# A 128-column matmul at the head of every burst of 64x64 matmuls in a chunked recurrence

**Profile.** One profiled execution on the slowest core, in us unless ns is written; L12 is line 12 of the kernel. 1 busy time (PEld: TensorE's weight loads), 2 busy tenths in 40 slices (PEclk: granted clock), 3 DMA queues, 4 the chain that ended last, 5 costly groups with the idle time before them and its releaser, 6 DMA issues. The chain is left out here.

```text
span 3471.0 us, 44760 instructions
## 1 busy us (share of the span) xinstructions
PE 2602.3 (75%) x17734; PEld 1859.7 (54%) x17734; DVE 2062.2 (59%) x3915; ACT 665.0 (19%) x1422; POOL 1338.2 (39%) x1094
## 2 busy tenths in 40 slices
PE   6878563674886187888856567799999788887777
PEld 5767452562332175777744445578887567322222
DVE  6546989888755878999977987334333544000001
ACT  1122002201111012222322200132323322000001
POOL 0001476687777766777754656100000100000000
PEclk8989785787998597999977788989999888999998
DMA  8617798899999998999988799423342335999997
GB/s 327 208 37 243 256 326 295 311 382 364 363 369 404 379 352 278 367 400 394 400 313 281 254 383 346 171 68 115 112 117 80 110 123 230 407 428 427 429 428 319
DMA packets 391246, 1006.31 MB, mean 290 GB/s; under 512 B 30621, under 2 KB 234755, under 8 KB 375939
## 3 DMA queue, kind: packets, MB, share of 16 engines
q0 software_dynamic: 150912, 549.52, 42.0%
q1 hardware_dynamic: 207808, 405.44, 31.7%
q10 hardware_dynamic: 32323, 48.60, 4.0%
HBM read 971.99 MB, written 31.46 MB: 289 GB/s over the span
## 5 line engine op out<-in xcount | busy, mean ns | idle before, releaser
L1604 POOL DMA_INDIRECT ring<-in_peer_u_dram,index x512 | 681.9, 1332 | 344.6 <-DVE ring L1676 165.0
L1604 POOL DMA_INDIRECT ring<-in_peer_v_dram,index x512 | 608.8, 1189 | 277.8 <-DVE h_rows_b L1682 133.1
L352 PE MATMUL bank<-hT,weights 128*128 128x256 f32 x1984 | 452.8, 393 | 97.6 <-DVEq L149 46.9
L352 PEld LDWEIGHTS bank<-hT,weights 128*128 128x128 f32 x1984 | 391.2, 198 | 158.5 <-issue 91.7
L1997 PE MATMUL bank<-hT,weights 128*128 128x256 f32 x1792 | 422.4, 390 | 3.1 <-DVE weights L2195 3.1
L1997 PEld LDWEIGHTS bank<-hT,weights 128*128 128x128 f32 x1792 | 337.7, 193 | 53.8 <-DVE weights L2195 3.5
L1682 DVE SCALAR_TENSOR_TENSOR h_rows_b<-ring,coef,h_rows_b 128x1024 f32<-128x1024 f32 x238 | 305.2, 1282 | 50.0 <-DMA ring<-in_peer_v_dram,index 31.3
L1676 DVE SCALAR_TENSOR_TENSOR ring<-ring,h_rows_a 128x1024 f32<-128x1024 f32 x256 | 305.1, 1222 | 40.2 <-DMA ring<-in_peer_u_dram,index 37.4
L1676 DVE SCALAR_TENSOR_TENSOR ring<-ring,h_rows_b 128x1024 f32<-128x1024 f32 x256 | 300.4, 1225 | 7.7 <-DMA ring<-in_peer_u_dram,index 7.2
L1695 PE MATMUL bank<-ring,weights 128*128 128x512 f32 x512 | 237.7, 610 | 70.2 <-ACT weights L1717 45.4
L2675 POOL TENSOR_TENSOR sd_inn<-sd_inn,ssd_y 128x1024 f32<-128x1024 f32 x8 | 18.8, 2350 | 595.2 <-ACT sd_inn L2764 595.2
(11 more groups left out here) (563 smaller groups left out, 3991.2 us busy)
## 6 DMA issues: line engine op xcount, KB each, us to landing
weights<-in_w_in_dram SPq DMA_DIRECT2D x112, 512.0 KB, 4.0
weights<-in_w_in_dram SPq DMA_DIRECT2D x54, 1024.0 KB, 11.8
xp_near<-in_w_exp_gate_dram SPq DMA_DIRECT2D x9, 4096.0 KB, 34.4
xp_far<-in_w_exp_up_dram SPq DMA_DIRECT2D x9, 4096.0 KB, 32.8
xp_near<-in_w_exp_up_dram SPq DMA_DIRECT2D x7, 4096.0 KB, 33.9
xp_far<-in_w_exp_gate_dram SPq DMA_DIRECT2D x7, 4096.0 KB, 35.6
xp_far<-in_w_exp_down_dram SPq DMA_DIRECT2D x7, 4096.0 KB, 34.4
xp_near<-in_w_exp_down_dram SPq DMA_DIRECT2D x6, 4096.0 KB, 34.5
```

Of the source, the lines that this page charges most:

```text
L352: ins = pe.matmul(m.ps[b][:, 0:TH], m.weights[:, s, k, c * P:(c + 1) * P], rhs(k), start=(k == 0), stop=(k == k_tiles - 1))
L1604: pool.indirect_dma_start(out=self.ring[:, n % RING, :], out_offset=None, in_=self.tables[table], in_offset=bass.IndirectOffsetOnAxis(ap=s ...
```

**Timings so far.**

- median of 3 runs: 3477.43 us (3472.81 to 3480.12)
- the profiled execution: 3472.81 us, its span 3471.0 us
- granted TensorE clock, mean of the span: 0.866
- TensorE matmuls busy: 2602.3 us (75%)
- VectorE busy: 2062.2 us (59%)
- recurrence of the first half, about: 1395 to 1800 us of the span
- recurrence of the second half, about: 2350 to 2680 us of the span

**Reference program.**

```python
def step(state, inp):
    r_t, w_t, k_t, v_t, kk_t, a_t = inp
    sa = jnp.einsum('bhij,bhj->bhi', state, -kk_t)
    state = (state * w_t[:, :, None, :]
             + sa[..., None] * (kk_t * a_t)[:, :, None, :]
             + v_t[..., None] * k_t[:, :, None, :])
    y_t = jnp.einsum('bhij,bhj->bhi', state, r_t)
    return state, y_t

state0 = jnp.zeros((B_, RWKV_HEADS, RWKV_HEAD, RWKV_HEAD), f32)
_, ys = lax.scan(step, state0, xs)
```

**Modification.**

`heads` gets a further argument, `wide`: 128 columns of the same stationary operand, beginning with the 64 of the first pair. The first matmul of each call now takes 64 partitions of `wide`, 128 columns, as its stationary operand and writes all 128 partitions of the bank's first 64 columns. Where the call has a single term, it takes the place of the 64x64 matmul of the first head; where it has two or three, that matmul follows as before. What it writes to partitions 64 to 127 is written over by the next head's matmul, which starts afresh.

```diff
-        def heads(pe, bank, *terms):
+        def heads(pe, bank, wide, *terms):
@@
                     for n, (lhs, rhs) in enumerate(terms):
                         o, l = bank[q, t * RC:(t + 1) * RC], lhs[q, t, :]
                         rr = rhs[q, t, :] if len(rhs.shape) == 3 else rhs[q, h * RH:(h + 1) * RH]
+                        if t == h == n == 0:
+                            ins = pe.matmul(bank[:, 0:RC], wide[q, :], rr, start=True, stop=True)
+                            if len(terms) == 1:
+                                continue
                         ins = pe.matmul(o, l, rr, start=(n == 0), stop=(n == len(terms) - 1))
@@
                     A, B, K, R_, V = (now(x, c) for x in (alpha, beta, kappa, rho, v))
+                    a2, b2, k2, v2 = (f2(x)[:, c * RC:c * RC + 2 * RC] for x in (alpha, beta, kappa, v))
@@
-                    for b, l, rr in ((0, B, A), (1, A, B), (2, K, A),
-                                         (5, V, m.ident), (6, B, m.ident), (7, K, m.ident)):
-                        heads(pe, m.ps[b], (l, rr)).then_inc(made, 1)
+                    for b, l2, l, rr in ((0, b2, B, A), (1, a2, A, B), (2, k2, K, A),
+                                         (5, v2, V, m.ident), (6, b2, B, m.ident), (7, k2, K, m.ident)):
+                        heads(pe, m.ps[b], l2, (l, rr)).then_inc(made, 1)
@@
-                    heads(pe, m.ps[7], (A, state), (GAK, VT)).then_inc(tail_made, 1)
+                    heads(pe, m.ps[7], a2, (A, state), (GAK, VT)).then_inc(tail_made, 1)
@@
-                        heads(pe, m.ps[0], (NL[:, l - 1], Y)).then_inc(t_made, 1)
+                        heads(pe, m.ps[0], f2(NL[:, l - 1, 0:2]), (NL[:, l - 1], Y)).then_inc(t_made, 1)
@@
-                            heads(pe, m.ps[l], ((B, K)[l - 1], R_)).then_inc(made, 1)
+                            heads(pe, m.ps[l], (b2, k2)[l - 1], ((B, K)[l - 1], R_)).then_inc(made, 1)
@@
-                        heads(pe, m.ps[5], (X, TM)).then_inc(xy_made, 1)
+                        heads(pe, m.ps[5], f2(X[:, 0:2]), (X, TM)).then_inc(xy_made, 1)
                         if l < R_LEVELS - 1:
-                            heads(pe, m.ps[6], (TM, X)).then_inc(xy_made, 1)
+                            heads(pe, m.ps[6], f2(TM[:, 0:2]), (TM, X)).then_inc(xy_made, 1)
@@
-                    heads(pe, m.ps[0], (Y, R)).then_inc(tail_made, 1)
+                    heads(pe, m.ps[0], f2(Y[:, 0:2]), (Y, R)).then_inc(tail_made, 1)
@@
-                    heads(pe, m.ps[1], (state, R_), (U, GRB), (VT, GRK)).then_inc(tail_made, 1)
-                    heads(pe, m.ps[2], (BT, U), (KT_, VT)).then_inc(tail_made, 1)
+                    heads(pe, m.ps[1], f2(state[:, 0:2]), (state, R_), (U, GRB), (VT, GRK)).then_inc(tail_made, 1)
+                    heads(pe, m.ps[2], room[:, 0, RC:3 * RC], (BT, U), (KT_, VT)).then_inc(tail_made, 1)
```

**Predicted.** It took TensorE to bound the second half's recurrence, VectorE and the transfers the first. With 14 us from the second half and nothing from the first, 3477 + 14 = 3491 us, range 3472 to 3510.

**Effect.** Run time went up by 1.8%.

| | before | after |
|---|---|---|
| median | 3478.77 us (3472.81 to 3481.49, 4 runs) | 3539.41 us (3536.32 to 3541.42, 4 runs) |
| ratio | 1 | 1.0178 (95% interval 1.0163 to 1.0194) |
| span of the profiled execution | 3471.0 us | 3546.1 us |
| recurrence of the first half | 384.6 us | 409.1 us |
| recurrence of the second half | 317.4 us | 361.2 us |

The change costs 61 us. A recurrence is measured here from the first to the last start of a 64x64 matmul in the trace. The two together are 68 us longer. (Between the two profiled executions lie 75 us; the first recurrence began 10.5 us later in the one of after, at 1406 us for 1395, with no changed instruction ahead of it. Over the profiled executions of this study that start lay between 1395 and 1414 us, so a few microseconds of a single profile mean nothing.)

What follows compares the result with a forecast made beforehand.

Steps and rivals of the forecast that it cites:

- Where TensorE sets the pace: Second half's recurrence: TensorE busy 321 of 330 us, so what the change adds to it counts almost one for one.
- The direction: Whole kernel: slower, given chance 0.63; within 0.2% had 0.25 and faster 0.12.
- the size of a burst's surcharge: Second half, 104 bursts: 0.06 us each at least, plus 0.13 per new shape step at most; 27 us in all.
- the wide matmul itself: Each burst of the second half: two double-width records cost 2 x 29 ns = 0.06 us more, 6 us over 104 calls.
- The step between shapes: Second half: at most 0.13 us per step, two new steps at 52 calls and one at 52, 20 us more.
- about half of the way between its least and its most: Second half: half-way given as 16 us; 14 taken for the whole kernel.
- The first half hidden behind VectorE and the transfers: First half's recurrence: added TensorE time mostly disappears behind VectorE (338 of 360 us) and DMA (share 1.04); nothing counted.
- The way to a faster kernel: Second half: wide matmul eases the 128x128-to-narrow step, saving 0.13 us at 52 returns, 7 us, for 3470 us; faster 0.12.

**Why the prediction was wrong.**

**The cause of the 61 us.** In each of the 208 bursts of 16 narrow (64x64) matmuls TensorE now changes to the 64x128 shape and back, and runs the wide matmul by itself. Ahead of another burst that makes a burst 1.43 us long where it took 0.94; over all bursts of the second half it is 0.43 us each. With a second 64x64 matmul in place of the wide one the kernel took 3493.2 us, 9.5 over the kernel before on that chip; with two wide ones in each burst it took 3600.3 us where they stood side by side and 3627.9 where they stood apart. In the second half's recurrence a second wide matmul beside the first added 0.22 us to a burst, one standing apart 0.50. So it is not one matmul more, but the change of shape (about 0.28 us to and fro, 0.14 a step) and the wide matmul's lone run (about 0.22 us). With the wide matmuls in the second half alone the kernel took 3524.1 us, 43.5 over before: some 44 of the 61 us come from the second half and some 17 from the first.

**Where TensorE sets the pace: right.** The prediction said that TensorE is the limit in the second half's recurrence, so that what is added to it counts in full. TensorE was busy throughout there before and after, its waits stayed at about 3 us, and the recurrence went from 317.4 to 361.2 us.

**The direction: right; the size of a burst's surcharge: wrong.** For the second half the prediction gave the wide matmul 0.06 us and each new step between shapes at most 0.13, 27 us at the very most, and took 14 for the whole kernel. The second half alone cost 44.
- The term that was mis-sized is the wide matmul itself: 0.22 us for 0.06, over 104 bursts 23 us for the prediction's 7. The 0.06 us came from doubling 29 ns a record. But 29 ns is half of 58: narrow records start 4 to 7 ns apart, two every 58 ns. A matmul over all 128 columns has no partner; two of its records start 160 ns apart, and four in a row 160, 111 and 112. And the narrow matmul whose place it takes ran beside another, so that leaving it out saves nothing.
- The step between shapes was sized well at its upper bound: 0.13 us for 0.14 measured, over the 156 new steps of the second half (two at each of the 52 bursts behind another burst, one at each of the 52 behind a 128x128 matmul) 20 us for 22. The prediction read it where a burst meets a 128x128 matmul, and it carried over to the 64x128 shape. What failed is that the prediction then took about half of the way between its least and its most, as if the steps might cost nothing (half-way between its 7 and 27 is 17, not 16, and no row stands behind the 14). They cost in full: 23 + 22 = 45 us, and 44 were measured.

The Trainium skill, page "TensorEngine Tiling (Array Packing)", section "Tiling Modes", under "Key Properties", says that changing the tiling mode, other than changing the tile within a mode, drains TensorE, and that different tiles can load weights and multiply in parallel. The trace is in line with both: 148 and 202 ns at the changes, pairs every 58 ns within a mode. The page's rule, read beside the diff, puts a drain on both sides of every wide matmul.

**The first half hidden behind VectorE and the transfers: wrong.** The prediction put nothing down for the first half, since VectorE was busy there 338 us of 360 and the DMA engines all of the time. The first half cost 17 us by the medians, 24 in the one profile. VectorE hid some 26 us: TensorE's waits for it fell from 49 to 23 us. The rest was not hidden. By the program the two engines hand each other the product and the sum of every level, and where TensorE's part of a turn became longer than VectorE's, VectorE stood still: its waits for TensorE went from 4 to 31 us, and its busy time over the recurrence stayed at 361. The DMA share fell from 1.04 to 0.99, so the transfers were no floor either. A busy share of 94% did not say how much of TensorE's extra time would fall on its waits.

**The way to a faster kernel: not borne out.** The prediction's strongest rival was that the wide matmul eases the step from the 128x128 shape to the narrow one. A 128x128 stretch of eight records takes 1.92 us to the next start with a wide matmul behind it and 1.93 with a narrow one: nothing was eased.

**Left over.** That the wide matmul's columns are written again by the very next one plays no part: with the wide matmul on the seventh pair the ratio was 1.0195, its interval (1.0161 to 1.0229) holding the 1.0178 of the change, and the 202 ns from the wide matmul to the next narrow one stayed. How the 0.28 us, and the 0.22, divide between emptying the array and loading weights was not tried apart; the weight loads of the wide matmul are recorded at 182 to 186 ns for mostly 129 to 135 of a narrow one at full clock.

**What to carry to other kernels.**

The small matmuls of the upper and lower heads were cheap here because they ran two at a time in one shape; a single matmul of another shape among them costs both ways, here half a microsecond where a narrow matmul took 58 ns. Price such a matmul by counting changes of shape and lone runs, from start times of single records, not from its columns. And where two engines hand work to and fro, a busy share of 94% on one sheltered only about half of what was added to the other: look at which waits for which, turn by turn. When two runs agree, compare their clocks before calling them alike.

**What was not expected of the hardware.**

With two wide matmuls to a burst, side by side, TensorE's granted clock fell at the beginning of the second recurrence and stayed low while the records show the engine working without a gap. Windows of that run, from the stretch before on (us, busy PE, PEld, DVE, ACT, POOL, clock, DMA share, GB/s):

```profile
2392.00:2412.00 20.00, 17.25 (x73) 12.54 (x69) 18.45 (x25) 1.02 (x2) 0.00 (x0) 0.80 0.00 0
2412.00:2425.00 13.00, 13.00 (x160) 12.02 (x160) 6.01 (x6) 0.58 (x1) 0.00 (x0) 0.57 0.51 163
2425.00:2438.00 13.00, 13.00 (x99) 11.11 (x99) 0.00 (x0) 3.58 (x7) 0.00 (x0) 0.77 0.16 43
2438.00:2451.00 13.00, 13.00 (x194) 11.54 (x189) 3.71 (x8) 1.54 (x4) 0.00 (x0) 1.00 0.20 63
```

And the same place in the changed kernel, with one wide matmul to a burst, and in the one that has it in the second half only:

```profile
2385.00:2398.00 13.00, 12.47 (x210) 11.25 (x211) 6.21 (x7) 3.70 (x6) 0.00 (x0) 1.00 0.52 164
2362.00:2375.00 13.00, 12.71 (x204) 11.54 (x205) 6.01 (x6) 3.69 (x6) 0.00 (x0) 0.87 0.52 163
```

With two side by side TensorE was busy in all of the 26 us, at 0.57 and 0.77 of full speed (0.5 is its lower level, 1.2 GHz). It had waited 2.75 us just before the recurrence's first burst; the clock fell 1.9 us after that wait ended, stayed at the lower level for 17 us of narrow and wide matmuls, and rose during the 128x128 matmuls that began at 2428 us. By the two shares that is 26 - 13 x (0.57 + 0.77) = 8.6 us of the run. With the two apart it was much the same (0.58 and 0.63, 10.3 us). The changed kernel has the same wait, of 2.77 us, and no fall; with the wide matmul on the seventh pair, and with it in the second half only, the clock fell at the same place for 3.4 us. So in these profiles a TensorE that the records show busy was granted the lower clock for up to 20 us, longest in the two with two wide matmuls to a burst. Each is one profile, and why the fall lasts is not shown. The change itself does not owe the loss of its second recurrence to this, which ran at 1.00 throughout; its first had 0.93 before and after.
